# The heads of a recurrent mixer beside its projections: a new order of work on five engines

**Profile.** The page is one execution under the profiler, slowest core; times in us unless marked ns, Lnnn a source line. Parts: engine busy times, 40 slices in busy tenths (PEclk is TensorE's granted clock), DMA queues, the critical chain, the costliest instruction groups (busy, mean ns, idle before and its releaser), DMA issues.

```text
span 1416.7 us, 18027 instructions
## 1 busy us (share of the span) xinstructions
PE 1394.7 (98%) x7310; PEld 1186.8 (84%) x7310; DVE 1025.3 (72%) x1303; ACT 718.2 (51%) x927; POOL 81.6 (6%) x118
## 2 busy tenths in 40 slices
PE   9999999999999999999999999999999999999997
PEld 8788888988888878888799978788888889998886
DVE  5887677976988669788667976678746653664865
ACT  5543347466443464434576675554335644555433
POOL 1000001001000010000100342100000100000000
PEclk9999999999999999999999999999999999999999
DMA  9898875845888749888544612588755554455542
GB/s 385 339 350 305 317 256 182 309 178 189 351 344 348 298 156 349 329 345 319 207 150 164 223 63 87 179 328 323 284 193 208 182 211 158 149 177 180 201 150 110
DMA packets 50498, 339.07 MB, mean 239 GB/s; under 512 B 6720, under 2 KB 8432, under 8 KB 10352
## 3 DMA queue, kind: packets, MB, share of 16 engines
q1 hardware_dynamic: 50416, 337.92, 63.9%
HBM read 336.81 MB, written 2.66 MB: 240 GB/s over the span
## 4 chain that ended last, share of the span: by engine, by line
PE 82%; DVE 9%; ACT 4%; DMA 3%; issue 1%; POOL 1%; SPq 0%; ACTq 0%; POOLq 0%; DVEq 0%
PE ps L1050 79%; DMA raw<-units 3%; DVE wlo L1704 3%; DVE hf L2110 2%; ACT whi L566 1%; PE ps L1268 1%; ACT hf L647 1%; PE ps L1159 1%; DVE M L1714 0%; POOL ssx L483 0%; DVE xboth L1779 0%; PE ps L1528 0%; ACT xboth L651 0%; DVE unit_at L1704 0%; ACT hf L641 0%
## 5 line engine op out<-in xcount | busy, mean ns | idle before, releaser
L1050 PE MATMUL ps<-whi,xboth 128*128 128x512 f32 x2848 | 907.0, 393 | 2.7 <-DVE xboth L1861 1.3
L1050 PEld LDWEIGHTS ps<-whi,xboth 128*128 128x128 f32 x2848 | 535.4, 188 | 120.1 <-issue 4.7
L1704 DVE TENSOR_TENSOR wlo<-raw,whi 128x2048 fp32r<-128x2048 f32 x210 | 481.7, 2299 | 182.7 <-ACT whi L566 182.3
L1050 PE MATMUL ps<-wlo,xboth 128*128 128x512 f32 x1424 | 555.3, 390 | 0.0
L566 ACT ACTIVATE whi<-raw 128x2048 fp32r<-128x2048 f32 x216 | 413.2, 1916 | 184.2 <-DMA raw<-units 184.0
L1050 PEld LDWEIGHTS ps<-wlo,xboth 128*128 128x128 f32 x1424 | 268.0, 188 | 52.3
L1050 PE MATMUL ps<-xboth,whi 128*128 128x256 f32 (+1 forms) x1152 | 254.6, 310 | 0.1
L1050 PEld LDWEIGHTS ps<-xboth,whi 128*128 128x128 f32 x1152 | 187.9, 190 | 12.4 <-ACT hf L833 0.3
L1050 PE MATMUL ps<-xboth,wlo 128*128 128x256 f32 x704 | 198.1, 281 | 0.0
L1714 DVE SCALAR_TENSOR_TENSOR M<-M 128x1024 f32<-128x1024 f32 x160 | 189.0, 1219 | 0.9 <-DMA M<-ada_units 0.8
L1050 PEld LDWEIGHTS ps<-xboth,wlo 128*128 128x128 f32 x704 | 133.9, 190 | 0.0
(11 more groups left out here) (244 smaller groups left out, 884.4 us busy)
## 6 DMA issues: line engine op xcount, KB each, us to landing
raw<-units SPq DMA_DIRECT2D x216, 1024.0 KB, 4.9
M<-ada_units SPq DMA_DIRECT2D x82, 1024.0 KB, 7.2
M<-units SPq DMA_DIRECT2D x12, 1024.0 KB, 5.7
gp<-gate_rows SPq DMA_DIRECT2D x7, 512.0 KB, 6.1
bias_copies<-bias_by_distance SPq DMA_DIRECT2D x1, 1536.0 KB, 9.2
M<-cvec SPq DMA_DIRECT2D x2, 512.0 KB, 4.4
x<-x_in SPq DMA_DIRECT2D x1, 1024.0 KB, 6.0
ada_a<-ada_units SPq DMA_DIRECT2D x1, 1024.0 KB, 20.0
```

Source lines behind the costliest of these rows:

```text
L1050: return pe.matmul(out, lhsT, rhs, start=start, stop=stop, skip_group_check=True)
L1704: dve.tensor_tensor(rest(u), landed(u), rounded(u).bitcast(F32), ALU.subtract).then_inc(w_lo, 1)
```

**Timings so far.**

| | before |
|---|---|
| median of three runs | 1417.42 us (1414.92 to 1418.89) |
| the profiled execution: own time, span | 1418.44 us, 1416.7 us |
| TensorE matmul, weight load | 1394.7 us (98%), 1186.8 us (84%) |
| VectorE, ScalarE, GpSimd | 1025.3 us (72%), 718.2 us (51%), 81.6 us (6%) |
| mean granted TensorE clock | 0.997 |
| chain that ended last, by engine | TensorE 82%, VectorE 9%, ScalarE 4%, DMA 3% |

**Task.**

```python
def mamba2_mixer(h, w_in, conv_w, conv_b, dt_bias, A_log, D_skip, norm_w, w_out):
    proj = h @ w_in
    z, xbc, dt = jnp.split(proj, [MB_DI, MB_DI + MB_CONV_DIM], axis=-1)
    xbc = lax.conv_general_dilated(xbc, conv_w[:, None, :], ..., padding=[(MB_CONV - 1, 0)], ...)
    xbc = jax.nn.silu(xbc + conv_b)
    xs, Bm, Cm = jnp.split(xbc, ...)
    dt = jax.nn.softplus(dt + dt_bias)
    A = -jnp.exp(A_log)
    ...                                     # per chunk of 128 tokens:
    a = jnp.cumsum(dt * A, axis=1)
    w = (Cc @ Bc)[..., None] * jnp.exp(seg) * dt[:, None]       # 32 heads in 4 groups
    y = w @ x + exp(a) * (Cc @ state)
    ...
    y = (y + D_skip * xs) * jax.nn.silu(z)
    y = y * lax.rsqrt(jnp.mean(y * y, axis=-1) + EPS)           # per group of 512
    return (y * norm_w) @ w_out
```

**Change tried.** The first four feature blocks stay as they were. Blocks 4 and 5 are cut into eight feature pieces: three of them, both transposes of the first half of x and a fourth piece come before the first decays, a fifth behind them, and the other three stand beside head pairs 0 to 2. The z pieces stand beside pairs 3 to 13 (two halves at a time up to pair 7). The convolution accumulates in xcT itself in place of a buffer `cacc`; the decayed weights take turns in three buffers instead of four. Groups 0 and 2 of heads write banks 6 and 7, groups 1 and 3 write 4 and 5. The Silu of blocks 4 and 5 moves to pair 4. GpSimd's multiplications are dealt anew, and the squares of group 0 and the scaling of groups 0 and 1 move to VectorE. `feature_piece`, which the mixer now calls, was there before:

```diff
-        cacc = hf[:, 4:8, :]
-        E_late = hfl[:, 0:1536].rearrange("p (a b) -> p a b", b=768)
-        W_mb = [E_early[:, 0, :], E_early[:, 1, :], E_late[:, 0, :], E_late[:, 1, :]]
+        W_mb = [E_early[:, 0, :], E_early[:, 1, :], hfl[:, 1024:1792]]
-        TURNED = (0, 2, 4, 6)
+        TURNED = (6, 2, 4, 6)
...
# GpSimd
-                    for half in range(2):
-                        pool.wait_ge(S["mb_xs"], 2 * half + 2)
-                        for f in (times_dt, times_d):
-                            f(2 * half)
-                            f(2 * half + 1)
-                    for gr in range(GROUPS):
-                        pool.wait_ge(S["mb_ss"], 2 * gr + 2)
-                        inv_rms(sg[:, 0, 2 * gr:2 * gr + 2], sg[:, 1, 2 * gr:2 * gr + 2], 512, S["mb_rs"])
-                        if gr < 2:
...
-                                pool.tensor_scalar(zs[:, t, s_], zs[:, t, s_], sg[:, 1, 2 * gr + t:2 * gr + t + 1], None,
+                    def group_rms(gr):
+                        pool.wait_ge(S["mb_ss"], 2 * gr + 2)
+                        inv_rms(sg[:, 0, 2 * gr:2 * gr + 2], sg[:, 1, 2 * gr:2 * gr + 2], 512, S["mb_rs"])
+                    pool.wait_ge(S["mb_xs"], 2)
+                    for gr in range(2):
+                        for t in range(T):
+                            times_dt(gr, t)
+                    times_d(0)
+                    times_d(1)
+                    for t in range(T):
+                        pool.wait_ge(S["mb_xs"], 3 + t)
+                        times_dt(2, t)
+                    group_rms(0)
+                    times_d(2)
+                    for t in range(T):
+                        times_dt(3, t)
+                    group_rms(1)
+                    times_d(3)
+                    group_rms(2)
+                    group_rms(3)
...
# ScalarE
-                            act.wait_ge(S["mb_conv"], i * 2)
-                            act.wait_ge(S["mb_silu"], i * 2)
+                            act.wait_ge(S["mb_conv"], 2 * i - 1 + b)
...
-                    for i in range(6):
+                    for i in range(4):
...
-                        if i == 4:
-                            x_by_token(0)
-                            x_by_token(1)
...
-                        if p >= 4:
-                            act.wait_ge(S["mb_y"], p - 3)
+                        if p >= 3:
+                            act.wait_ge(S["mb_y"], p - 2)
...
+                    x_by_token(0)
+                    x_by_token(1)
+                    wait_bank(0, u0 + 12, j0 + 4)
+                    ev_x(0, 4)
+                    hi(u0 + 16)
+                    wait_bank(1, u0 + 12, j0 + 4)
+                    ev_x(1, 4)
                     decays_first(0)
                     decays_first(1)
+                    hi(u0 + 17)
                     decays_second(0)
-                    hi(u0 + 20)
                     for p in range(15):
                         decays_second(p + 1)
                         if p + 2 < 16:
                             decays_first(p + 2)
...
+                        if p in (0, 3, 5, 8, 9, 11):
+                            hi(u0 + {0: 18, 3: 19, 5: 20, 8: 21, 9: 22, 11: 23}[p])
+                        if p in (1, 2):
+                            wait_bank(p - 1, u0 + 14, j0 + 5)
+                            ev_x(p - 1, 5)
                         if p == 4:
-                            hi(u0 + 22)
...
+                            for i in (4, 5):
+                                for b in range(2):
+                                    silu_x(b, i)
+                        if p in (6, 7):
+                            x_by_token(p - 4)
+                            ev_z2(0, p - 6)
+                        if p in (12, 13):
+                            ev_z2(1, p - 12)
+                        if p == 14:
                             turned_hi(0)
...
# TensorE
-                    feature_block(u0 + 12, j0 + 4)
-                    pe.wait_ge(S["mb_cbm"], GROUPS)
-                    x_by_token(0)
-                    x_by_token(1)
-                    feature_block(u0 + 14, j0 + 5, first_decays)
...
-                            o0, o1 = (ps[:, 4 + 2 * (gr % 2) + t, hh * HD:(hh + 1) * HD] for t in range(2))
+                            o0, o1 = (ps[:, 6 - 2 * (gr % 2) + t, hh * HD:(hh + 1) * HD] for t in range(2))
...
-                    ALL = (0, 1, 2, 3)
+                    def z_half(k):
+
+                        z_piece(k // 2, range(2 * (k % 2), 2 * (k % 2) + 2))
+
                     for p in range(3):
-                        z_piece(p, ALL)
-                    x_by_token(2)
+                        feature_piece(p, u0 + 12, j0 + 4)
+                    pe.wait_ge(S["mb_cbm"], GROUPS)
+                    x_by_token(0)
+                    x_by_token(1)
+                    feature_piece(3, u0 + 12, j0 + 4)
+                    first_decays()
+                    feature_piece(4, u0 + 12, j0 + 4)
                     decay_masked(0)
-                    z_piece(3, ALL[:2])
                     for p in range(16):
-                        if p == 2:
-                            x_by_token(3)
-                        if 0 < p < 10:
-                            z_piece(3 + p // 2, ALL[2 * (p % 2):2 * (p % 2) + 2])
-                        if p == 12:
+                        if p in (6, 7):
+                            x_by_token(p - 4)
+                        if p < 3:
+                            feature_piece(5 + p, u0 + 12, j0 + 4)
+                        elif p < 8:
+                            z_half(2 * p - 6)
+                            z_half(2 * p - 5)
+                        elif p < 14:
+                            z_half(p + 2)
+                        if p == 14:
                             turn_y(0)
...
# VectorE
-                                    out=cacc[:, q, sh:SEQ], in0=cin[:, q, 0:SEQ - sh], scalar=cols[:, col:col + 1],
-                                    in1=cacc[:, q, sh:SEQ], op0=ALU.mult, op1=ALU.add)
+                                    out=xcT[:, i * 4 + q, sh:SEQ], in0=cin[:, q, 0:SEQ - sh], scalar=cols[:, col:col + 1],
+                                    in1=xcT[:, i * 4 + q, sh:SEQ], op0=ALU.mult, op1=ALU.add)
...
-                    for i in range(1, 6):
+                    for i in range(1, 4):
...
+                    lo(u0 + 15)
+                    convolve(0, 4)
+                    lo(u0 + 16)
+                    convolve(1, 4)
...
-                    lo(u0 + 19)
                     for p in range(16):
                         weights(p)
-                        if p in (0, 2, 6, 8):
-                            lo(u0 + {0: 20, 2: 21, 6: 22, 8: 23}[p])
-                        if p in (4, 9, 12):
+                        if p in (0, 1, 5, 6, 11):
+                            lo(u0 + {0: 17, 1: 18, 5: 19, 6: 20, 11: 21}[p])
+                        if p in (2, 3):
+                            convolve(p - 2, 5)
+                        if p in (4, 8, 12):
                             add_dx(p // 4 - 1)
-                        if p in (5, 9):
+                        if p in (4, 9):
                             times_z(p // 4 - 1)
-                        if p in (10, 11):
-                            square(1, p - 10)
+                        if p in (7, 10):
...
+                                square(p // 10, t)
+                        if p == 13:
+                            normed(0)
+                            normed(1)
                     turned_lo(0)
                     times_z(2)
+                    lo(u0 + 22)
                     turned_lo(1)
```

More of the change, by code:

```diff
@@ L505, in by_head, with times_dt @@
                         return xs[:, t, gr * 512:(gr + 1) * 512].rearrange("p (h d) -> p h d", d=HD)
[L507 to L513, removed]
+                    def times_dt(gr, t):
+                        v_ = slice((gr % 2) * 512, (gr % 2 + 1) * 512)
+                        pool.tensor_tensor(
+                            xdt[gr // 2][:, t, v_].rearrange("p (h d) -> p h d", d=HD), by_head(gr, t),
+                            colb[:, 2 + t, gr * HPG:(gr + 1) * HPG].unsqueeze(2).to_broadcast([P, HPG, HD]),
+                            ALU.mult).then_inc(S["mb_xdt"], 1)
                     def times_d(gr):
@@ L524, in _ @@
                     pool.wait_ge(S["mb_cbm"], GROUPS)
-                    for half in range(2):
-                        pool.wait_ge(S["mb_xs"], 2 * half + 2)
-                        for f in (times_dt, times_d):
-                            f(2 * half)
-                            f(2 * half + 1)
-                    for gr in range(GROUPS):
-                        pool.wait_ge(S["mb_ss"], 2 * gr + 2)
-                        inv_rms(sg[:, 0, 2 * gr:2 * gr + 2], sg[:, 1, 2 * gr:2 * gr + 2], 512, S["mb_rs"])
-                        if gr < 2:
-                            s_ = slice(gr * 512, (gr + 1) * 512)
-                            for t in range(T):
```

(79 more changed lines are left out.)

**After the run.** Change in run time: +0.37%.

| | before | after |
|---|---|---|
| median of six runs | 1417.35 us (1414.92 to 1418.89) | 1422.58 us (1420.35 to 1424.13) |
| ratio to before, 95% interval | | 1.0037 [1.0026, 1.0047] |
| the profiled execution: own time, span | 1418.44, 1416.7 us | 1421.30, 1419.5 us |
| TensorE matmul busy | 1394.7 us | 1393.0 us |
| GpSimd busy | 81.6 us | 75.2 us |

The kernel became slower by 5.2 us, 0.37%.

A forecast was written before the change was run, and what follows sets the result against it. The prediction took TensorE to bound the stage, so only its idle time and lost clock counted. It summed -7.7 + 3 + 1.5 + 1 = -2.2 us and predicted 1415.0 us, range 1410 to 1420.

The forecast's parts named there:

- TensorE bounds the stage: Heads, 812 to 866 us: TensorE is busy for all but a few microseconds, so only its idle time and lost clock count.
- spreading the projection pieces over the head pairs: End of the heads: pieces reach up to head pair 13, leaving two bare pairs instead of six; clock drop and idle time go.
- the pool to win from, 7.7 us: Heads and just behind: TensorE idle 2.7 us until 849.5 and 1.6 us to 866, plus 3.4 us of lost clock.
- a new wait of 3 us before head pair 0: Before the first weights: 12 to 13 us of VectorE work beside GpSimd against about 10 us of TensorE's; adds about 3 us.
- 1.5 us for the exponential's table load: Behind the fifth block's eviction: the load, 1.28 us, should hold TensorE another 1.5 us.
- 1 us left for the last two bare pairs: End of the heads: allowance of 1 us for the two head pairs that still have no projection beside them.
- nothing for the late Silu's two table loads: Amid the exponentials: two more loads, 2.6 us of ScalarE, which projection pieces of pairs 4 and 5 should cover.
- I expect the clock drop to go.: Behind the bare stretch ending the heads: granted clock of 0.65 and 0.66 for 10 us, costing 3.4 us, would vanish.
- the forecast of -2.2: Whole kernel: the sum of pool, new wait, table load and bare pairs, -2.2 us, about 1415 us.
- The way to be slower that was named: Pairs 0 to 3: GpSimd contention persists, loads uncovered, each pair waits a microsecond or two, clock falls; near 1423 us; slower: 0.16.

**Why the prediction was wrong.**

The main cause of the 5.2 us: in the new order TensorE stands idle for 4.6 us in front of head pair 0, waiting for VectorE, and its clock falls to half behind that. With VectorE's first two weight multiplications put ahead of the split and the convolution that end the fifth feature block, the kernel took as long as before (ratio 0.9999, interval 0.9990 to 1.0008). With the wait kept but filled with 20 idle matrix products, so that the clock stayed at 1.00, the loss fell from 0.37% to 0.17%.

In the traces waits and half clock together go with the span to within 1.2 us (waits of TensorE from 780 to 870 us, to 875 where the Silu is left out; half clock as lost work, the lost share of the clock times the time TensorE worked at it). The rows after the first two are the changed kernel with one edit each, run in another series in which the kernel before had a median of 1415.81 instead of 1417.35 us, so a microsecond between rows means little:

| kernel | waits | half clock | sum, less before's | span, less before's |
|---|---|---|---|---|
| before | 4.2 | 3.4 | 0 | 0 |
| after | 8.6 | 2.3 | +3.3 | +2.8 |
| identity copies in place of the late Silu of blocks 4 and 5 | 8.5 | 5.4 | +6.3 | +5.1 |
| wait filled with idle products | 8.5 (4.6 of it filled) | 0 | +0.9 | 0.0 |
| first two weights ahead of the second convolution | 5.8 | 1.7 | -0.1 | -0.9 |
| GpSimd's multiplications by D held back | 5.4 | 1.7 | -0.5 | -0.7 |

Point by point:

- Right: that TensorE bounds the stage, so that only idle time and clock count; and that spreading the projection pieces over the head pairs removes idle time and half clock at the end of the heads. From 849.5 to 866 us TensorE went from 14.90 us busy to 16.50, and the granted clock between 860 and 870 us from 0.65 to 1.00.
- Right for some executions only: the pool to win from, 7.7 us, made of 4.3 us of idle TensorE and 3.4 us of half clock behind the heads. Both stand in the profiled execution, whose mean granted clock was 0.997. But in the series of 31 executions of the kernel before, 19 had a mean of 0.999 (0.9985 at the least), which leaves at most 2.1 us of lost clock in the whole execution: there the 3.4 us were not to be won. Their median was 1415.21 us, that of the nine executions at 0.997 1418.05.
- Right in kind and too small: a new wait of 3 us before head pair 0, from 12 to 13 us of VectorE's work in front of the first weights against about 10 us of TensorE's. VectorE's chain was foreseen to the microsecond (12.55 us from the first convolution at 791.78 to the start of the weights at 804.33), but TensorE also waits for the weights themselves, 0.95 us. And TensorE had less to do: from the end of the fifth block at 791.95 to the start of the wait at 800.85 us are 8.9 us, of which 1.45 us were themselves a wait, so that 7.4 us of work stood in place of 10. VectorE's 13.5 us ran against 8.9, and the wait was 4.58 us. GpSimd's part in it is shown: with its four multiplications by D moved away the convolution fell from 6.97 to 4.73 us and the wait to 1.51 us. The Trainium skill, on the page "SBUF — State Buffer", section "Who interferes with whom", says that a VectorE instruction with two inputs in SBUF contends with a GpSimd instruction that reads SBUF. The trace agrees: the convolution's six instructions took 1.16 us each, as the eight of GpSimd beside them did (9.17 / 8 = 1.15 us), and 0.45 us each without them.
- Right in size: 1.5 us for the exponential's table load in front of the first decays (1.45 us measured), 1 us left for the last two bare pairs (0.42 us), nothing for the late Silu's two table loads amid the exponentials: with identity copies in its place, which need no load, all long waits stayed the same. But the 1.45 us lie within the time of VectorE's chain, so by the timeline they added nothing of their own: without them TensorE would have come to the wait for the weights that much earlier, and waited about 6 us there (an estimate, 4.58 + 1.45).
- Not in the sum: two waits for ScalarE's evictions at head pairs 7 and 8, in the trace of after of 0.81 and 1.29 us, where x is transposed and part of z is evicted between exponentials.
- The step that failed: "I expect the clock drop to go." It moved. The sum counted 3.4 us of half clock as won and charged nothing for the half clock that the new wait, itself a term of the sum, would bring. In the trace of after TensorE worked at half clock behind the wait, for 2.3 us of lost work; filling the wait gave back 2.8 us by the ratios, 2.4 by the medians. With the wait at 4.6 instead of 3, the evictions and the clock, the forecast of -2.2 becomes -2.2 + 1.6 + 2.1 + 2.3 = +3.8 us by this trace, and about +7 with the 5.4 us of half clock in the trace of the kernel with identity copies; the median lies between, at +5.2.
- The way to be slower that was named (GpSimd slows VectorE through pairs 0 to 3, the loads of the late Silu are not covered, each pair waits and the clock falls) ended near 1423 us. That this is close to the measured 1422.58 is in part luck: of its steps GpSimd's contention and the falling clock came true, but only pair 0 had a long wait, GpSimd was done by 799.6 us, before it, and the loads were covered.

What stays open: the kernel without any long wait was not built, so whether all of the 7.7 us can be won isn't known. With the first weights early, a wait of 1.36 us at head pair 2 and a half clock behind it remained, and the time was that of before. Nor was ScalarE's order changed in front of VectorE's chain, where VectorE stood idle for 4.50 us until the fifth block was evicted behind the transposed x, and no run gave back the fourth weight buffer, so that three cost nothing is not shown.

**What to carry to other kernels.**

When work is moved so that a bound engine gets something to do at one end, find the first moment at which it needs the result of the moved chain, and set the whole chain, at its contended durations, against the work that is left in front of that moment. Charge each new wait of TensorE twice: once for the idle time, and once for the half clock that can follow it, whose length differed between the traces here. A clock drop that leaves one place is won only if it does not come back behind a wait elsewhere. And before counting it as a pool, see from the mean clocks of several executions how often it is there.

**What the runs showed that was not expected.**

The half clock differs from execution to execution. Behind 4.6 us of idle time TensorE worked about 4.6 us at the 1.2 GHz level in the trace of the changed kernel and 7.7 us in that of the kernel with identity copies in place of the late Silu, whose program is the same up to head pair 4. A wait of 1.3 us at head pair 8 was followed by a drop in that trace and by none in four others. The Trainium skill, on the page "TensorE: Matmul & The Clock Gate", section "What's actually happening", says that the warm-up at the half clock at the start of a kernel varies between runs of one kernel; no figure here is from the start of the kernel, but behind a wait inside it these two traces show a spread too.

The 31 executions of the kernel before show what that is worth in time. Between the 19 at a mean granted clock of 0.999 and its nine at 0.997 lie 2.8 us of median time, and 0.002 of 1416 us are 2.8 us. All six executions of the changed kernel lie at 0.996 or 0.997; with the wait filled, ten of twelve lie at 0.998 or 0.999. Single profiles of such kernels can therefore differ from the medians: here 2.8 us between the profiled spans against 5.2 us between the medians.

Putting GpSimd's work off did not make it cheaper: its four multiplications by D took 4.76 us beside the convolutions and 9.82 us when held back, where they met VectorE's weights, splits and the next convolution instead. It cost nothing there, because no head waited for them.
